# Two more tile slots, the first tiles as halves, and the first eight experts from eight keys a list

**Trace summary.** One profiled execution on the slowest core, in us unless ns is written; L12 is line 12 of the kernel. 1 busy time (PEld: TensorE's weight loads), 2 busy tenths in 40 slices (PEclk: granted clock), 3 DMA queues, 4 the chain that ended last, 5 costly groups with the idle time before them and its releaser, 6 DMA issues.

```text
span 783.6 us, 6844 instructions; the slowest of 8 cores (776.4 to 783.6 us)
## 1 busy us (share of the span) xinstructions
PE 574.6 (73%) x2678; PEld 310.8 (40%) x2678; DVE 363.4 (46%) x609; ACT 141.5 (18%) x186; POOL 202.6 (26%) x171
## 2 busy tenths in 40 slices
PE   6999999999999999999650453545555555555665
PEld 6885665777777769545210110101111111111111
DVE  4965676343123432455599983343333443333100
ACT  5836453331314111013000000000000000000100
POOL 0110011000000000002337467453445444454100
PEclk8999999999999999999865668766556555555799
DMA  8994666989887779999999999999999999999995
GB/s 255 329 336 145 205 203 200 316 248 298 250 257 227 199 224 330 337 325 324 314 332 335 330 330 333 330 333 335 333 334 336 333 336 335 334 334 333 337 335 176
DMA packets 32722, 231.84 MB, mean 296 GB/s; under 512 B 3937, under 2 KB 4081, under 8 KB 4785
## 3 DMA queue, kind: packets, MB, share of 16 engines
q0 software_dynamic: 19152, 137.37, 52.5%
q1 hardware_dynamic: 13106, 93.86, 37.9%
q10 hardware_dynamic: 432, 0.17, 0.1%
HBM read 230.86 MB, written 0.52 MB: 295 GB/s over the span
## 4 chain that ended last, share of the span: by engine, by line
PE 43%; DMA 41%; DVE 6%; issue 4%; POOL 3%; ACT 2%; another core or an unknown queue 1%; DVEq 0%; POOLq 0%; SPq 0%; ACTq 0%
DMA late<-peer_v,vbuf 29%; PE psum L762 6%; DMA ring<-peer_v,vbuf 6%; DMA ring<-peer_u,vbuf 4%; PE psum L734 3%; PE psum L735 3%; PE psum L736 3%; PE psum L784 3%; PE psum L702 3%; PE psum L704 3%; PE psum L703 3%; PE psum L1127 2%; DMA ring<-weights 2%; PE psum L773 2%; PE psum L717 1%
## 5 line engine op out<-in xcount | busy, mean ns | idle before, releaser
L1127 PE MATMUL psum<-late 128*64 128x512 f32 x232 | 87.8, 901 | 98.9 <-DMA late<-peer_v,vbuf 53.0
L1563 DVE SCALAR_TENSOR_TENSOR ring<-ring,late 128x2048 f32<-128x2048 f32 x37 | 84.4, 2291 | 102.3 <-DMA ring<-peer_u,vbuf 102.3
L1127 PEld LDWEIGHTS psum<-late 128*64 128x64 f32 x232 | 19.6, 188 | 169.4 <-DMA late<-peer_v,vbuf 86.6
L1127 PE MATMUL psum<-ring,late 128*64 128x512 f32 x152 | 56.7, 886 | 40.7 <-DMA ring<-peer_v,vbuf 40.7
L1148 DVE TENSOR_TENSOR w_parts<-ring,w_parts 128x2048 fp32r<-128x2048 f32 x23 | 52.7, 2292 | 58.2 <-ACT w_parts L473 58.0
L1127 PE MATMUL psum<-ring_more,late 128*64 128x512 f32 x128 | 48.8, 906 | 39.1 <-DMA ring_more<-peer_v,vbuf 39.1
L461 POOL DMA_INDIRECT late<-peer_v,vbuf x29 | 49.6, 1711 | 56.6 <-PE psum L1127 49.2
L1563 DVE SCALAR_TENSOR_TENSOR ring_more<-ring_more,late 128x2048 f32<-128x2048 f32 x16 | 36.6, 2290 | 40.4 <-DMA ring_more<-peer_u,vbuf 40.4
L668 ACT ACTIVATE vbuf<-vbuf 128x16 f32<-128x16 f32 x4 | 0.9, 216 | 299.9 <-DVE ring L1563 299.9
L473 ACT CAST w_parts<-ring 128x2048 fp32r<-128x2048 f32 x24 | 45.7, 1903 | 43.6 <-PE psum L719 17.7
L461 POOL DMA_INDIRECT ring<-peer_u,vbuf x37 | 44.4, 1200 | 24.0 <-issue 10.1
(11 more groups left out here) (244 smaller groups left out, 930.5 us busy)
## 6 DMA issues: line engine op xcount, KB each, us to landing
ring<-weights SPq DMA_DIRECT2D x68, 1024.0 KB, 9.4
late<-weights SPq DMA_DIRECT2D x8, 1024.0 KB, 17.1
ring<-x_t SPq DMA_DIRECT2D x4, 1024.0 KB, 17.6
ring<-x_tok SPq DMA_DIRECT2D x4, 1024.0 KB, 11.3
ring_more<-weights SPq DMA_DIRECT2D x4, 1024.0 KB, 23.0
ring<-gate_w SPq DMA_DIRECT2D x1, 1024.0 KB, 22.6
late<-sub_keys POOLq DMA_DIRECT2D x1, 1024.0 KB, 12.0
ring<-peer_u,vbuf POOLq DMA_INDIRECT x37, 46.5
```

Of the source, the lines that this page charges most:

```text
L1127: last = nc.tensor.matmul(psum[OWN * e:OWN * (e + 1), H_BANKS[i]], spread[:, b % 2, k], v_rows[:, BLOCK * c:BLOCK * (c + 1)], start=False, ...
L1563: nc.vector.scalar_tensor_tensor(out=row, in0=row, scalar=1.0, in1=n2, op0=ALU.mult, op1=ALU.mult, accum_out=dots[:, r:r + 1]).then_inc(s_ ...
```

**Starting point.**

| what | value |
|---|---|
| time, median of 3 | 783.69 us (782.45 to 783.75) |
| profiled execution | 785.45 us, span of its slowest core 783.6 us |
| busy in that span | PE 574.6 us, DVE 363.4, POOL 202.6, ACT 141.5 |
| DMA | 231.84 MB, mean 296 GB/s; software queue (gathers, some tables) 137.37 MB, SyncE's queue 93.86 MB |
| chain that ended last | PE 43%, DMA 41%, DVE 6%, issue 4%, POOL 3% |

**Reference program.**

```python
h = x + hybrid_mixer(rms_norm(x, norm1_g), w_in, ..., w_out)
out = rms_norm(h + peer_ffn(rms_norm(h, norm2_g), ...), final_norm_g)

def peer_ffn(h, w_q, sub_keys, expert_u, expert_v):
    q = jnp.einsum('td,de->te', x, w_q).reshape(T, 8, 2, 128)
    s = jnp.einsum('thcd,hckd->thck', q, sub_keys)        # two lists of 128 scores
    sc, si = lax.top_k(s, 16)                             # 16 best of each list
    cand = (sc[:, :, 0, :, None] + sc[:, :, 1, None, :]).reshape(T, 8, 256)
    top_sc, top_ci = lax.top_k(cand, 16)                  # 16 best of the 256 sums
    experts = i1 * 128 + i2                               # from si at top_ci // 16, top_ci % 16
    gates = jax.nn.softmax(top_sc)
    # a = gelu(x . expert_u[experts]);  out = sum of (gates * a) * expert_v[experts]
```

**Patch.**

- The ring has nine slots for seven. The room comes from smaller working buffers, from value rows and mix parts that are packed closer, and from the DMA descriptor space of the indirect gathers, which is 4096 bytes of a partition (the default is 16384). Slots are now given out by the time at which they are expected to come free.
- The first x tile has its own place, in the working buffer, with the 16 columns of the norm's gain ahead of its first half; x and weight tile 0 are loaded as halves in turn, each with a semaphore of its own, and the split follows half by half. The separate load of the gain's columns is gone, and the tables load in one piece.
- `route` takes the eight best keys of each list, adds up their 64 pairs, and writes the first eight experts from these; the next eight keys, and the second eight experts from all 256 pairs, follow after that.
- The GLA keys are no longer scaled into a buffer of their own: they are read from PSUM, and the square of the inverse root is applied at the scores.

```diff
 
+FIRST_HALF = KD + D // 2
...
-RING = 7
+RING = 9
...
+def freed_at(n):
+
+    if n >= FIRST_GATHER:
+        return NTILES + n - FIRST_GATHER
+    what, m = LOADS[n]
+    if what == "x":
+        return m + 0.2
+    return m - 0.5 if m in SPLIT else m
 
 
 def all_places():
 
-    queue, found = deque(range(RING)), []
+    free, found = [(-1, p) for p in range(RING)] + [(m, p) for p, m in FREE_AFTER.items()], []
     for n in range(FIRST_GATHER + len(GATHERS)):
-        queue.extendleft(reversed(ADDED.get(n - turn_of(M_AB[1]), ())))
-        found.append(queue.popleft())
+        earliest = min(free)
+        free.remove(earliest)
+        found.append(earliest[1])
         if found[-1] < FIRST_ONCE:
-            queue.append(found[-1])
+            free.append((freed_at(n), found[-1]))
     return found
...
+        x_first_t = work[:, 3072:3072 + KD + D]
...
+        def features(i):
+
+            return x_first_t[:, KD:KD + D] if i == 0 else buffer(turn_of_features(i))
+
+        def gains_of(k):
+
+            return x_first_t[:, k:k + 1]
...
-            for n in range(FIRST_GATHER):
+            for i in range(2):
+                c, w = slice(FIRST_HALF * i, FIRST_HALF + D // 2 * i), slice(D // 2 * i, D // 2 * (i + 1))
+                sp.dma_start(x_first_t[:, c], x_first[:, c]).then_inc(s_first_x[i], 16)
+                sp.dma_start(buffer(0)[:, w], weights[0, :, w]).then_inc(s_first_w[i], 16)
+            for n in range(1, FIRST_GATHER):
                 place_free(sp, n)
                 what, m = LOADS[n]
                 if what == "x":
-                    src = x_t[m]
+                    src = x_t[m - 1]
...
 
+            pool.wait_ge(s_act_lo, QUARTER)
             pool.wait_ge(s_x_square, 2)
...
-                                         ACT.Copy, scale=r_tok[0:OWN, 2 * b:2 * b + 1]).then_inc(s_at_copied, 1)
+                                         ACT.Copy, scale=r_twice[0:OWN, 2 * b:2 * b + 1]).then_inc(s_at_copied, 1)
...
-                nc.scalar.activation(act_hi[:, k], buffer(turn_of_features(k // QUARTER))[:, BLOCK * (k % QUARTER):BLOCK * (k % QUARTER + 1)],
-                                     ACT.Copy, scale=const[:, C_N1 + k:C_N1 + k + 1]).then_inc(s_act_hi, 1)
-
-            eng.dma_start(const[:, C_N1:C_N2], table[:, C_N1:C_N2]).then_inc(s_gain_table, 16)
+                nc.scalar.activation(act_hi[:, k], features(k // QUARTER)[:, BLOCK * (k % QUARTER):BLOCK * (k % QUARTER + 1)],
+                                     ACT.Copy, scale=gains_of(k)).then_inc(s_act_hi, 1)
+
             eng.wait_ge(s_ones, 1)
             nc.scalar.activation(a_r, ones[:, 0:1], ACT.Copy)
-            eng.wait_ge(s_gain_table, 16)
-            landed(eng, turn_of_features(0))
-            for i in range(QUARTER):
-                features_hi(i)
-            landed(eng, turn_of(0))
-            for i in range(QUARTER):
-                c = slice(BLOCK * i, BLOCK * (i + 1))
-                nc.scalar.copy(w_hi[:, 0, c], buffer(turn_of(0))[:, c]).then_inc(s_first_hi, 1)
-            for c in (slice(0, C_N1), slice(C_N2, NCONST)):
-                eng.dma_start(const[:, c], table[:, c]).then_inc(s_table, 16)
+            for n in range(2):
+                eng.wait_ge(s_first_x[n], 16)
+                for i in (2 * n, 2 * n + 1):
+                    features_hi(i)
+                eng.wait_ge(s_first_w[n], 16)
+                for i in (2 * n, 2 * n + 1):
+                    c = slice(BLOCK * i, BLOCK * (i + 1))
+                    nc.scalar.copy(w_hi[:, 0, c], buffer(0)[:, c]).then_inc(s_first_hi, 1)
+            eng.dma_start(const[:, :], table).then_inc(s_table, 16)
...
-                nc.vector.tensor_tensor(gk, psum[:, bank_of(m)], r_bc, ALU.mult).then_inc(s_gk_taken, 1)
-                dve.wait_ge(s_gk_taken, h + 1)
+                keys_t = psum[:, bank_of(m)]
                 dve.wait_ge(s_decay, h + 1)
-                nc.vector.tensor_tensor(stored(ke), stored(gk), in_time(decay[:, n, 0:T]), ALU.mult).then_inc(s_decayed, 1)
+                nc.vector.tensor_tensor(stored(ke), stored(keys_t), in_time(decay[:, n, 0:T]), ALU.mult).then_inc(s_decayed, 1)
                 for d in range(2):
-                    nc.vector.tensor_tensor(kd[:, d], stored(gk)[:, :, 0:OWN], grow[:, d], ALU.mult).then_inc(s_decayed, 1)
+                    nc.vector.tensor_tensor(kd[:, d], stored(keys_t)[:, :, 0:OWN], grow[:, d], ALU.mult).then_inc(s_decayed, 1)
...
-                    out=act_lo[:, k], in0=buffer(turn_of_features(k // QUARTER))[:, BLOCK * (k % QUARTER):BLOCK * (k % QUARTER + 1)],
-                    scalar=const[:, C_N1 + k:C_N1 + k + 1], in1=act_hi[:, k].bitcast(F32), op0=ALU.mult, op1=ALU.subtract).then_inc(s_act_lo, 1)
-
-            dve.wait_ge(s_gain_table, 16)
-            for i in range(QUARTER):
-                features_lo(i)
-            for i in range(QUARTER):
-                dve.wait_ge(s_first_hi, i + 1)
-                c = slice(BLOCK * i, BLOCK * (i + 1))
-                nc.vector.tensor_tensor(w_lo[:, 0, c], buffer(turn_of(0))[:, c], w_hi[:, 0, c].bitcast(F32), ALU.subtract).then_inc(s_first_lo, 1)
+                    out=act_lo[:, k], in0=features(k // QUARTER)[:, BLOCK * (k % QUARTER):BLOCK * (k % QUARTER + 1)],
+                    scalar=gains_of(k), in1=act_hi[:, k].bitcast(F32), op0=ALU.mult, op1=ALU.subtract).then_inc(s_act_lo, 1)
+
+            for n in range(2):
+                dve.wait_ge(s_first_x[n], 16)
+                for i in (2 * n, 2 * n + 1):
+                    features_lo(i)
+                dve.wait_ge(s_first_w[n], 16)
+                for i in (2 * n, 2 * n + 1):
+                    dve.wait_ge(s_first_hi, i + 1)
+                    c = slice(BLOCK * i, BLOCK * (i + 1))
+                    nc.vector.tensor_tensor(w_lo[:, 0, c], buffer(0)[:, c], w_hi[:, 0, c].bitcast(F32), ALU.subtract).then_inc(s_first_lo, 1)
             add_squares(0)
             for i in range(1, XT):
...
-            def sixteen(*searches):
+            def best_eight(searches):
 
                 found = []
                 for values, cut, best, where in searches:
                     apart()
-                    found.append(link.mark(nc.vector.max(best[:, 0:8], values)))
-                removed = []
+                    found.append(link.mark(nc.vector.max(best[:, 0:EIGHT], values)))
                 for (values, cut, best, where), n in zip(searches, found):
                     link.after(n)
                     apart()
-                    removed.append(link.mark(nc.vector.match_replace(cut, best[:, 0:8], values, LOW)))
+                    last = link.mark(nc.vector.max_index(where[:, 0:EIGHT], best[:, 0:EIGHT], values))
+                link.after(last)
+
+            def next_eight(searches):
+
+                removed, found = [], []
                 for values, cut, best, where in searches:
                     apart()
-                    link.mark(nc.vector.max_index(where[:, 0:8], best[:, 0:8], values))
-                found = []
+                    removed.append(link.mark(nc.vector.match_replace(cut, best[:, 0:EIGHT], values, LOW)))
                 for (values, cut, best, where), n in zip(searches, removed):
                     link.after(n)
                     apart()
-                    found.append(link.mark(nc.vector.max(best[:, 8:16], cut)))
+                    found.append(link.mark(nc.vector.max(best[:, EIGHT:TOPK], cut)))
                 for (values, cut, best, where), n in zip(searches, found):
                     link.after(n)
                     apart()
-                    last = link.mark(nc.vector.max_index(where[:, 8:16], best[:, 8:16], cut))
+                    last = link.mark(nc.vector.max_index(where[:, EIGHT:TOPK], best[:, EIGHT:TOPK], cut))
                 link.after(last)
 
             def expert_ids(b, c):
 
-                c8 = slice(EIGHT * c, EIGHT * (c + 1))
-                link.mark(nc.vector.tensor_single_scalar(place_2[:, 0, c8], place[:, c8], 4, ALU.logical_shift_right))
-                link(nc.vector.tensor_single_scalar(place_2[:, 1, c8], place[:, c8], TOPK - 1, ALU.bitwise_and))
+                c8, n = slice(EIGHT * c, EIGHT * (c + 1)), EIGHT * (c + 1)
+                link.mark(nc.vector.tensor_single_scalar(place_2[:, 0, c8], place[:, c8], 3 + c, ALU.logical_shift_right))
+                link(nc.vector.tensor_single_scalar(place_2[:, 1, c8], place[:, c8], n - 1, ALU.bitwise_and))
                 link(nc.vector.tensor_copy(place_f[:, :, c8], place_2[:, :, c8]))
-                by_place = [P, 2, EIGHT, TOPK]
-                link(nc.vector.tensor_tensor(picked[:, :, c8], place_f[:, :, c8].unsqueeze(3).broadcast_to(by_place),
-                                             count_up.unsqueeze(1).unsqueeze(1).broadcast_to(by_place), ALU.is_equal))
-                link(nc.vector.tensor_tensor(picked[:, :, c8], picked[:, :, c8], idx_f.unsqueeze(2).broadcast_to(by_place), ALU.mult))
```

(137 more changed lines are left out.)

1 line of the change is left out of this document (removed).

**Estimate beforehand.** It took TensorE to bound the kernel until about 290 us and transfers at 330 to 335 GB/s from 300 us to the end. Gains of 5 + 2.2 + 2, some 9.5 us, gave 774 us, between 769 and 780.

**After the run.** The edit cost 2.0% of the run time.

The changed kernel takes 798.54 us, median of five runs (798.26 to 799.30), against 782.97 us for the kernel before (five runs, 780.93 to 783.75). The ratio is 1.020, with a 95% interval of 1.018 to 1.022: slower by 2%, where 774 us was forecast.

A forecast was written before the change was run, and what follows sets the result against it.

The forecast's parts named there:

- 1 us more from matmuls at full clock, as the pause behind the warm-up shrinks: At the kernel's start, a shorter TensorE pause before the first weight tile keeps the clock full: 1 us gained.
- The start: Loading x and w as halves starts the first matmul at 9.5 to 10 us; with the clock gain, 5 us reach routing.
- TensorE is busy from there on: From the first matmul to the routing TensorE has no waits, so the whole 5 us gained at the start travels on.
- The routing: From key-score copy to first gather, finding eight experts from 64 pairs for 256 takes 5.2 us instead of 7.4: 2.2 us.
- The two slots: Before the gathers, loads lie up to 2 MB further ahead, worth 6 us at 334 GB/s; 2 us counted.
- the strongest way to the slower side: Quartered descriptor space leaves holes in the gather stream: 0.1 us for each of 128 gathers, about 787 us; no chance given.
- The dropped copy of the GLA keys: The copy of the gated keys lies beside a busy TensorE, so dropping it counts nothing.
- its sum 5 + 2.2 + 2: Total gain from the earlier start, shorter routing and two more slots, written as some 9.5 us.

**Why the prediction was wrong.**

**The main cause.** The changed kernel is slower because in every run one or two pairs of neighbouring cores end some 20 us after the others, and in the profiled run the two had a TensorE clock of 0.81 for 160 us. The prediction said that the changed kernel starts TensorE earlier, that the shorter pause behind the warm-up saves a microsecond more by keeping the clock full, and that all this travels to the end. The pause is where it broke. The step that failed is "1 us more from matmuls at full clock, as the pause behind the warm-up shrinks": the shrunk pause was counted as a gain of 1 us, and two of eight cores lost some 22 us behind it. In the kernel before, TensorE stood still 2.6 to 5.4 us between the warm-up and the first weight tile, all eight cores went down to half clock, and all were back at full clock by 20 us and went on there. In the changed kernel the first tile comes earlier, the pause is at most 2.3 us, and in the profiled run cores 6 and 7, which stood still 1.24 and 1.35 us and went on at full clock, fell together at 15 us to a granted clock of 0.81 (the fall, below) and kept it to 175 us, but for a few us at half. They copy the first key scores, the step that the routing starts from, at 377 us, while the other six cores do so at 353 to 358 (mean 355.3), and they end at 796 us against 770 to 776. The slowest core is the time.

Three results, all from a second chip, show that the length of the warm-up, and so of the pause, decides whether pairs fall. With the changed kernel's warm-up cut from 26 to 10 products, so that the pause is 4.5 to 5.6 us, no pair fell in four runs and the kernel took 780.45 us, 0.65% less than the kernel before (ratio 0.9935, 0.9916 to 0.9954); with seven slots and the same cut no pair fell in nine runs. With the warm-up of the kernel before lengthened from 26 to 38 products and nothing else, so that its pause was at most 2.1 us, four runs took 803.29 to 805.40 us, with one or two pairs slow (at 0.81 in the profiled one), and six took 782.38 to 785.88; with 26 products none of 34 runs there lies between 788 and 820 us. With 46 products there and the pause gone on most cores, all eight worked densely at full clock from the start, none fell, and it took 784.08 us. So neither an early start nor dense work on all cores does it, and with seven slots for nine in the changed kernel three of four runs still took 800.1 to 804.6 us. The changed kernel itself was not run on the second chip.

How a short pause leads to the fall is not shown. In each of the five pairs that were traced falling, both cores had stood still for 0.6 to 2.1 us and had gone on at full clock; four pairs did so in the first 25 us and did not fall, and six more did so at some 140 us, behind a pause of 1.60 or 1.66 us, and did not fall either. What else it takes, and why two neighbours fall together, stays open. The Trainium skill, TensorE: Matmul & The Clock Gate, section Seeing it yourself, describes a peak-current limiter that takes the whole die to 13/16 of the clock when three of its cores run dense matmuls, and holds it while the load lasts. The level agrees, 13/16 is 0.8125 and the trace has 0.81. The rest doesn't: here a pair fell while the two other cores of its die and the four of the other were at 1.00 for all but a few us, eight cores ran densely at 1.00 in the kernel before (core 2 was busy 40 of 40 us from 20 to 60 us), and the clock of core 7 came back at 175 us with TensorE busy all of 174 to 180 us. The measurement decides. By that rule the kernel before would have been at 0.81 as well, and the change would have cost nothing by it.

**The other steps**, by the six cores of the profiled run that did not fall:

- The start. It put the first product 4 us earlier, at 9.5 to 10 us, and 1 us more by clock. Over eight cores the first product moved from 13.3 us (12.45 to 14.09) to 10.6 (10.09 to 11.19), 2.7 us; 14.09, from which it counted, is the latest core. Then the first weight tile is done before x's second tile has been split, a new wait of up to 2.4 us at 20 us on all but two cores. At the copy of the first key scores 2.3 us are left (357.5 on the mean before, 355.3 on the six cores), not 5. So a second step failed, the sentence that TensorE is busy from there on: it stood still at 20 us, and the start was sized too large.
- The routing. 2.2 us were predicted for finding the first eight experts from 64 pairs; from the copy to the first gather it went from 7.36 to 4.94 us, 2.4 us. Right.
- The two slots. 2 of 6 us were counted, since a gather can't start before its expert is known. Measured in the changed kernel with 10 warm-up products, where no pair fell, it took 783.16 us with seven slots and 780.45 with nine, 2.7 us; with nine the DMA moves 7 GB/s from 360 to 365 us on one core, whose first gather is issued at 361.98. Right in kind and near in size.
- The smaller descriptor space of the gathers, the strongest way to the slower side, cost nothing visible: the stream in 500 to 600 us is 336 GB/s, 334 before. No run undid it alone. The forecast looked for the danger in the stream and not in the clock.
- The dropped copy of the GLA keys was counted as nothing. No run undid it alone.

The six cores end at 773.6 us on the mean, 6.8 us before the mean of the kernel before (780.4), near 2.3 + 2.4 + 2.7 = 7.4; the forecast wrote some 9.5 for its sum 5 + 2.2 + 2, which is 9.2. So without the fall the change is a gain of some 5 us in the time, as the run with 10 warm-up products has it (780.45 against 785.7), and the fall turned it into a loss of 16 (798.54 against 782.97).

**What to carry to other kernels.**

Whoever shortens a wait ahead of dense work on all cores changes how long TensorE stands still, and should read the granted clock of every core in the stretch behind it, not the mean of the slowest: here a number of warm-up products, 10 for 26, decided between 798.5 us and 780.5 (on two chips), and with seven slots, on one chip, between 800 to 805 us in three of four runs and 781 to 785 in nine. A wait that is gone may uncover the next one (here x's second tile at 20 us): lengthening the warm-up of the changed kernel to 36 products removed the first pause, and four of its runs still took 800 to 802 us, four 781 to 782; in the traced slow one the pair fell behind the wait at 20 us.

**What was not expected of the hardware.**

A granted clock of 0.81 on two neighbouring cores at once, beside other cores at 1.00, for some 160 us in each of the five pairs traced (15 to 175, 15.5 to 175.5, 26 to 185.5, 18 to 178, 18.5 to 178), ending with TensorE busy throughout on both sides. And the clock of a core that stood still: behind a pause of 1.86 us one core of the changed kernel was at 0.50 from 12 to 15 us, while two cores kept 1.00 through pauses of 4.53 us with 10 warm-up products.
